# Prompt attention: tokens on the partitions for the weighted values, 1/sum applied by VectorE, and a rolled loop

### What does this kernel compute?

```python
ATT_BRANCHES = ((128, 1), (512, 4), (2048, 16))        # (window, dilation)

def attention_prompt(q, k, v):                         # [1, 1024, 8 heads, 64]
    parts = [dilated_branch_prompt(q, k, v, d, w // d) for (w, d) in ATT_BRANCHES]
    out = combine_branches(parts).astype(q.dtype)
    ...

def dilated_branch_prompt(q, k, v, dil, steps):
    ...
    s = jnp.einsum('brnqhd,brnkhd->brnhqk', qb, kw)    # masked to the window
    m = jnp.max(s, axis=-1)
    p = jnp.exp(s - m[..., None])
    l = jnp.sum(p, axis=-1)
    acc = jnp.einsum('brnhqk,brnkhd->brnqhd', p, vw)
    ...

def combine_branches(parts):
    w = jnp.exp(m - jnp.max(m, axis=0, keepdims=True))
    return jnp.sum(w[..., None] * acc, axis=0) / jnp.sum(w * l, axis=0)[..., None]
```

### What does the change do?

In the weighted values the operands change places: the transposed probabilities (128x128) are the loaded weights and the values (128x64) the moving operand, so that tokens lie on the partitions of the result. VectorE then multiplies the tile of both heads by 1/sum straight from its row sums, and the scaled identity (`share`), the multiplication by ones and the copy to `spread` go. In their place TensorE transposes each finished tile of 128x128 (`turn_out`), and ScalarE copies it to its place (`copy_out`). The two turns become a hardware loop (`Fori`) on TensorE, VectorE and ScalarE: the values' address and the values waited for depend on the loop's register, and a number of waits are followed by an increment of a semaphore that nothing waits for (`settled`).

```diff
-        shares = at(word, 2, P); word += 2 * P
-        spread = at(word, 2, P); word += 2 * P
+        out_tok = at(word, 2, P); word += 2 * P
...
+        settled = {e: sem(f"settled_{e}") for e in ("pe", "act", "dve")}
...
         @block.tensor
         def _(pe):
-            for turns in range(H // 2 // PAIRS):
+            with pe.Fori(0, H // 2 // PAIRS) as turns:
                 def scores(n):
                     ...
                     if n % (2 * TT) == 0:
                         pe.wait_ge(pair_staged, turns * (2 * PAIRS) + 2 * pair + 2)
+                        pe.sem_inc(settled["pe"], 1)
                     pe.wait_ge(scores_read, turns * BLOCKS + n + 1)
+                    pe.sem_inc(settled["pe"], 1)
...
                 def values(n):
                     pe.wait_ge(piece_copied, turns * PIECES + before[n + 1] + SPARE)
+                    pe.sem_inc(settled["pe"], 1)
                     pe.wait_ge(out_copied, turns * TILES + n // 2 + 1)
+                    pe.sem_inc(settled["pe"], 1)
                     for k in range(i + 1):
-                        last = pe.matmul(psum[64 * half:64 * half + 64, 6 + n // 2 % 2, 0:P],
-                                         at(V0 + k * 512 + turns * (PAIRS * P) + pair * P + 64 * half, 64),
+                        last = pe.matmul(psum[:, 6 + n // 2 % 2, 64 * half:64 * half + 64],
                                          turned[:, n % 2, k * P:(k + 1) * P],
+                                         arena[:, bass.ds(V0 + k * 512 + turns * (PAIRS * P) + pair * P + 64 * half, 64)],
                                          start=k == 0, stop=k == i)
-                    pe.wait_ge(share_ready, turns * BLOCKS + n + 1)
-                    pe.matmul(psum[64 * half:64 * half + 64, 6 + n // 2 % 2, P:2 * P], m["ones"][:, 0:64],
-                              shares[:, n % 2, :], start=True, stop=True).then_inc(values_ready, 1)
+                    last.then_inc(values_ready, 1)
+                def turn_out(t):
+                    pe.wait_ge(out_scaled, turns * TILES + t + 1)
+                    pe.transpose(psum[:, 6 + t % 2, P:2 * P], out_tok[:, t % 2, :], m["ident"]).then_inc(out_turned, 1)
                 scores(0)
                 for n in range(BLOCKS):
                     ...
                         values(n - 1)
+                    if n >= 3 and n % 2 == 1:
+                        turn_out(n // 2 - 1)
                 values(BLOCKS - 1)
+                turn_out(TILES - 1)
...
         @block.vector
         def _(dve):
-            for turns in range(H // 2 // PAIRS):
+            with dve.Fori(0, H // 2 // PAIRS) as turns:
                 def add_bias(n):
                     dve.wait_ge(scores_ready, turns * BLOCKS + n + 1)
+                    dve.sem_inc(settled["dve"], 1)
                     dve.wait_ge(piece_copied, turns * PIECES + SPARE + (before[n - 1] if n else -pieces[-1]))
+                    dve.sem_inc(settled["dve"], 1)
...
-                def share(n):
-                    dve.wait_ge(exp_ready, turns * BLOCKS + n + 1)
-                    dve.wait_ge(values_ready, turns * BLOCKS + n + 1)
-                    dve.reciprocal(inv[:, n // 2 % 2, n % 2:n % 2 + 1], total[:, n // 2 % 2, n % 2:n % 2 + 1])
+                def scale_out(t):
+                    dve.wait_ge(values_ready, turns * BLOCKS + 2 * t + 4)
+                    dve.sem_inc(settled["dve"], 1)
+                    dve.reciprocal(inv[:, t % 2, :], total[:, t % 2, :])
                     dve.drain()
-                    dve.tensor_scalar(shares[:, n % 2, :], m["ident"], inv[:, n // 2 % 2, n % 2:n % 2 + 1], None,
-                                      ALU.mult).then_inc(share_ready, 1)
-                def scale_out(t):
-                    dve.wait_ge(values_ready, turns * BLOCKS + 2 * t + 4)
-                    dve.tensor_copy(spread[:, t % 2, :], psum[:, 6 + t % 2, P:2 * P])
-                    dve.drain()
-                    dve.tensor_tensor(at(XT0 + i * P + pair * T + turns * (PAIRS * T), P), psum[:, 6 + t % 2, 0:P],
-                                      spread[:, t % 2, :], ALU.mult).then_inc(out_copied, 1)
+                    dve.tensor_tensor(out_tok[:, t % 2, :].rearrange("p (h d) -> p h d", h=2),
+                                      psum[:, 6 + t % 2, 0:P].rearrange("p (h d) -> p h d", h=2),
+                                      inv[:, t % 2, :].unsqueeze(2).broadcast_to([P, 2, 64]),
+                                      ALU.mult).then_inc(out_scaled, 1)
...
         @block.scalar
         def _(act):
-            for turns in range(H // 2 // PAIRS):
+            with act.Fori(0, H // 2 // PAIRS) as turns:
...
                 def copy_pieces(n):
                     act.wait_ge(values_ready, turns * BLOCKS + n + 1)
+                    act.sem_inc(settled["act"], 1)
...
+                def copy_out(t):
+                    act.wait_ge(out_turned, turns * TILES + t + 1)
+                    act.sem_inc(settled["act"], 1)
+                    act.copy(arena[:, bass.ds(XT0 + i * P + pair * T + turns * (PAIRS * T), P)],
+                             psum[:, 6 + t % 2, P:2 * P]).then_inc(out_copied, 1)
                 for n in range(BLOCKS):
                     exps(n)
                     if n >= 1:
                         copy_pieces(n - 1)
+                    if n >= 4 and n % 2 == 0:
+                        copy_out(n // 2 - 2)
                 copy_pieces(BLOCKS - 1)
+                copy_out(TILES - 2)
+                copy_out(TILES - 1)
```

More of the change, by code:

```diff
@@ L408, in attend_prompt @@
 def attend_prompt(nc, x, m, kv_out, windows_shifted):
-    psum, at = m["psum"], m["at"]
+    psum, at, arena = m["psum"], m["at"], m["arena"]
     with ExitStack() as c:
@@ L435, in attend_prompt @@
         values_ready = sem("values_ready")
-        share_ready = sem("share_ready")
+        out_scaled = sem("out_scaled")
+        out_turned = sem("out_turned")
         out_copied = sem("out_copied")
+        settled = {e: sem(f"settled_{e}") for e in ("pe", "act", "dve")}
         block = c.enter_context(nc.Block())
@@ L537, in add_bias @@
                                       ALU.mult).then_inc(max_ready, 1)
-                def share(n):
-                    dve.wait_ge(exp_ready, turns * BLOCKS + n + 1)
-                    dve.wait_ge(values_ready, turns * BLOCKS + n + 1)
-                    dve.reciprocal(inv[:, n // 2 % 2, n % 2:n % 2 + 1], total[:, n // 2 % 2, n % 2:n % 2 + 1])
+                def scale_out(t):
+                    dve.wait_ge(values_ready, turns * BLOCKS + 2 * t + 4)
+                    dve.sem_inc(settled["dve"], 1)
+                    dve.reciprocal(inv[:, t % 2, :], total[:, t % 2, :])
                     dve.drain()
-                    dve.tensor_scalar(shares[:, n % 2, :], m["ident"], inv[:, n // 2 % 2, n % 2:n % 2 + 1], None,
-                                      ALU.mult).then_inc(share_ready, 1)
-                def scale_out(t):
-                    pair, i = divmod(t, TT)
-                    dve.wait_ge(values_ready, turns * BLOCKS + 2 * t + 4)
-                    dve.tensor_copy(spread[:, t % 2, :], psum[:, 6 + t % 2, P:2 * P])
-                    dve.drain()
-                    dve.tensor_tensor(at(XT0 + i * P + pair * T + turns * (PAIRS * T), P), psum[:, 6 + t % 2, 0:P],
-                                      spread[:, t % 2, :], ALU.mult).then_inc(out_copied, 1)
+                    dve.tensor_tensor(out_tok[:, t % 2, :].rearrange("p (h d) -> p h d", h=2),
+                                      psum[:, 6 + t % 2, 0:P].rearrange("p (h d) -> p h d", h=2),
+                                      inv[:, t % 2, :].unsqueeze(2).broadcast_to([P, 2, 64]),
+                                      ALU.mult).then_inc(out_scaled, 1)
                 for n in range(BLOCKS):
                     add_bias(n)
-                    if n >= 1:
-                        share(n - 1)
                     if n >= 3 and n % 2 == 1:
                         scale_out(n // 2 - 1)
-                share(BLOCKS - 1)
                 scale_out(TILES - 1)
@@ L586, in copy_pieces @@
                                  psum[:, 4 + (before[n] + b) % 2, 0:e - s]).then_inc(piece_copied, 1)
+                def copy_out(t):
+                    pair, i = divmod(t, TT)
+                    act.wait_ge(out_turned, turns * TILES + t + 1)
+                    act.sem_inc(settled["act"], 1)
+                    act.copy(arena[:, bass.ds(XT0 + i * P + pair * T + turns * (PAIRS * T), P)],
+                             psum[:, 6 + t % 2, P:2 * P]).then_inc(out_copied, 1)
                 for n in range(BLOCKS):
```

### What did one profiled run look like?

The page is one execution under the profiler, slowest core; times in us unless marked ns, Lnnn a source line. Parts: engine busy times, 40 slices in busy tenths (PEclk is TensorE's granted clock), DMA queues, the critical chain, the costliest instruction groups (busy, mean ns, idle before and its releaser), DMA issues. The chain is left out here.

```text
span 3673.5 us, 54562 instructions
## 1 busy us (share of the span) xinstructions
PE 3401.6 (93%) x20465; PEld 2070.5 (56%) x20465; DVE 2558.3 (70%) x5313; ACT 1301.6 (35%) x2564; POOL 1039.7 (28%) x1082
## 2 busy tenths in 40 slices
PE   7999898869699989899999999999799999999998
PEld 4668564258345655455656556565455555555554
DVE  4221343143322349999999999997888888888887
ACT  3000343132011012357677666673322222222222
POOL 0000000000000000378899998994211111111110
PEclk9999789965699999999999999999899999999998
DMA  3220933560321234387887877879987887788874
GB/s 139 95 111 16 336 114 123 212 209 1 129 74 51 86 111 171 139 252 255 280 291 275 284 269 276 285 276 357 349 296 292 297 294 288 292 294 299 294 285 157
DMA packets 210414, 794.75 MB, mean 216 GB/s; under 512 B 33504, under 2 KB 92000, under 8 KB 166144
## 3 DMA queue, kind: packets, MB, share of 16 engines
q1 hardware_dynamic: 173312, 523.16, 39.3%
q0 software_dynamic: 36864, 268.45, 20.7%
HBM read 660.86 MB, written 197.66 MB: 234 GB/s over the span
## 5 line engine op out<-in xcount | busy, mean ns | idle before, releaser
L1593 PE MATMUL psum<-arena 128*128 128x400 f16 x6144 | 1095.0, 336 | 49.2 <-DVE arena L1641 48.6
L1950 PE MATMUL psum<-arena 128*128 128x400 f16 x6144 | 1048.8, 332 | 27.7 <-DVE arena L1996 27.7
L1950 PEld LDWEIGHTS psum<-arena 128*128 128x128 f16 x6144 | 596.3, 97 | 480.2 <-DVE arena L1996 28.1
L1593 PEld LDWEIGHTS psum<-arena 128*128 128x128 f16 x6144 | 596.5, 99 | 476.1 <-DVE arena L1641 58.5
L1565 POOL TENSOR_SCALAR arena<-arena 128x128 f16<-128x128 f16 x800 | 712.9, 905 | 47.2 <-DVEq L1771 26.3
L115 POOL DMA_INDIRECT arena<-in_experts,arena x256 | 306.8, 1198 | 1176.9 <-DVE arena L148 1080.6
L134 ACT ACTIVATE arena<-arena 128x1 f32<-128x1 f32 x256 | 51.6, 202 | 925.9 <-DVE arena L127 925.9
L148 DVE SCALAR_TENSOR_TENSOR arena<-arena 128x1024 f32<-128x1024 f32 x256 | 331.1, 1293 | 19.5 <-issue 3.3
L2003 DVE TENSOR_TENSOR arena<-arena,psum 128x800 f32<-128x800 f32 x256 | 252.0, 984 | 107.0 <-PE psum L1950 107.0
L127 DVE CUSTOM_DVE_ANT_0 arena<-arena 128x1024 f32<-128x1024 f32 x256 | 311.1, 1218 | 18.3 <-DMA arena<-in_experts,arena 17.2
L1822 ACT ACTIVATE arena<-arena 128x128 f16<-128x128 f16 x800 | 245.0, 388 | 87.2 <-DVE arena L1779 87.0
(11 more groups left out here) (235 smaller groups left out, 3748.5 us busy)
## 6 DMA issues: line engine op xcount, KB each, us to landing
arena<-in_u_feat SPq DMA_DIRECT2D x128, 512.0 KB, 6.7
arena<-in_experts SPq DMA_DIRECT2D x128, 512.0 KB, 5.4
scratch_acts<-arena SPq DMA_DIRECT2D x128, 400.0 KB, 4.4
arena<-scratch_gates SPq DMA_DIRECT2D x32, 1600.0 KB, 8.0
arena<-scratch_acts SPq DMA_DIRECT2D x128, 400.0 KB, 6.6
scratch_gates<-arena SPq DMA_DIRECT2D x48, 1024.0 KB, 7.2
out_k_win_sample<-in_cache_k SPq DMA_DIRECT2D x32, 1022.0 KB, 28.6
out_v_win_sample<-in_cache_v SPq DMA_DIRECT2D x32, 1022.0 KB, 31.4
```

The costliest lines, as they stand in the source:

```text
L1593: last = pe.matmul(psum[:, 2 * p + k, 0:SLD], w[:, s, q, :], xs[:, q, k * SLD:(k + 1) * SLD], start=q == 0 and w is u_hi and xs is x_hi, s ...
L1950: last = pe.matmul(psum[:, 2 * (n % BANKS) + i, 0:SLD], w[:, s, k, q * P:(q + 1) * P], hs[:, s, k, i * SLD:(i + 1) * SLD], start=k == 0 an ...
```

### How fast was the old version?

| | |
|---|---|
| time, median of 3 runs | 3670.85 us (3668.94 to 3675.36) |
| profiled execution: own time | 3675.36 us |
| profiled execution: span in the trace | 3673.5 us |
| busy, PE / PEld / DVE / ACT / POOL | 3401.6 / 2070.5 / 2558.3 / 1301.6 / 1039.7 us |
| mean granted TensorE clock | 0.941 of full speed |

### Faster or slower?

Run time went up by 3.1%.

| | before | after |
|---|---|---|
| time, median | 3669.89 us (3665.40 to 3675.36) | 3784.69 us (3774.83 to 3786.13) |
| span of the profiled execution | 3673.5 us | 3775.4 us |
| mean granted TensorE clock | 0.941 | 0.908 |

The changed kernel is slower: ratio 1.0306, 95% interval 1.0284 to 1.0330, some 112 us. All of it is lost inside prompt attention. The last instruction of that stage that writes the output begins at 606.3 us before and at 714.6 us after, 108.3 us later, while the span grew by 101.9 us.

A forecast was written before the change was run, and what follows sets the result against it. The prediction took TensorE to bound the stage outside its starts. It summed -10 us (multiplications by ones less output transposes), +25 us (loop) and +2 us (registers) to +17 us, forecasting 3688 us, range 3640 to 3740 us.

The forecast's parts named there:

- TensorE bounds the stage, so its own time decides: Prompt attention outside its starts: TensorE's work follows with gaps of at most some 0.2 us; VectorE's losses are worth little.
- The values are paced by their loads, at the old rate of 0.11 us an instruction: Swapped values: 64 columns move but 128 load as weights, about 0.11 us again, so little gain.
- The multiplications by ones are worth 14 us, 10 with the output transposes taken off: 128 dropped instructions at about 0.11 us save 14 us; 32 output transposes give back about 4 us.
- The loop costs 0.4 us in each of 64 blocks, 25 us, and some 2 us for the values' registers: Waits and increments ahead of scores and values show 0.4 us a block, 25 us; value register operations add 2 us.
- The strongest way to the other side: value instructions of 0.06 us: Loads hide better, 576 value instructions take 0.06 us, gaining 29 us; registers computed ahead; about 3635 us; chance of faster 0.31.
- Slower was held to be the likeliest, at 0.52: Whole kernel: chances 0.31 faster, 0.17 within 0.2%, 0.52 slower.
- The terms that were in the sum: Multiplications by ones less output transposes -10 us, loop +25 us, values' registers +2 us: +17 us.

### Why was the prediction wrong?

The main cause of the measured +3.06% is TensorE's granted clock. With the swapped values it stays at 0.50 of full speed (1.2 GHz) through nearly all of prompt attention, where the kernel before has it at 0.96 to 1.00 (2.4 GHz) from about 410 us on but for one dip. With the changed kernel otherwise untouched, and the values made to stream 128 columns in place of 64, the clock rises again and the ratio to the kernel before falls from 1.0306 to 1.0021: that one edit gives back some 104 of the 112 us.

- *TensorE bounds the stage, so its own time decides.* The bound is right: in the changed kernel TensorE reads busy 40.00 of 40.00 us from 410 to 450 us. The price of its time is the step that failed. TensorE's durations in the sum, 0.11 us an instruction, were read at the full clock of the kernel before and carried over; that the clock could itself follow from what TensorE does was put at nothing, in the sum and in the range. In the changed kernel fourteen instructions of the values took 3.09 us in place of 1.74, and seven transposes, which the change doesn't touch, 1.76 in place of 0.98. The forecast was 3688 us (3640 to 3740); 3784.69 us were measured.
- *The values are paced by their loads, at the old rate of 0.11 us an instruction.* Right at full clock, and that is why the clock matters. In a short stretch in which the changed kernel had the full clock, 16 instructions that stream 64 columns began at 632.83 us and the next instruction at 634.66: 0.114 us each. With 128 columns behind the same loads they took 0.112 us. In the changed kernel the loads fill the time of the values: 2.00 of 2.00 us from 630 to 632 us. Halving the stream bought no time and left TensorE streaming at half its former rate while it did the values. The Trainium skill says of such a load ("TensorE: Matmul & The Clock Gate", section "LDWEIGHTS (loading the stationary operand)") that its time goes by the columns of the weights. The trace agrees that it grows with them: the median load at mostly full clock is 137 ns for 128x64 in the kernel before and 192 ns for 128x128 in the run with 128 streamed columns.
- *The multiplications by ones are worth 14 us, 10 with the output transposes taken off.* Near. Without them, and without VectorE's part of spreading 1/sum, the kernel before took 0.42% less (0.25 to 0.59%), 15 us, at a mean granted clock of 0.942 to 0.946, within the 0.939 to 0.947 of the kernel before. And of two kernels that both have the loop and the raised clock, the one with the change's other parts, at 128 streamed columns, took 3670.40 us and the one without them 3684.62 us.
- *The loop costs 0.4 us in each of 64 blocks, 25 us, and some 2 us for the values' registers.* The size was near, the place wrong. The loop alone on the kernel before cost 0.5% (0.29 to 0.70%), 11 to 26 us. But ahead of the values TensorE idled 11.9 us for issue in 58 gaps with the loop and 11.6 us in 57 gaps without it, and ahead of the scores, the start of the stage left out, 29.4 us against 29.1, so the groups of waits and increments cost nothing there. What the traces show is one gap where the loop turns, 6.57 us in place of 1.61, and a clock that comes back later behind it; over ten runs the mean granted clock was 0.938 to 0.943, against 0.939 to 0.947 in the kernel before. At half clock no cost of the loop is seen: the swap without any loop took 3778.78 us, with the same ratio of 1.0306.
- *The strongest way to the other side: value instructions of 0.06 us.* It didn't come; they kept 0.11 us at full clock, and most of them ran at half clock.
- *Slower was held to be the likeliest, at 0.52.* That the direction came true is luck: it rested on the loop, and the loss came from the clock.

One reading of the trace was off as well, without weight in the sum: the seven transposes and fourteen value instructions that it took for a block of tile 7 belong to tile 6.

The terms that were in the sum give +17 us; the run with the raised clock, which has them all, shows +7 us (ratio 1.0021, 1.0003 to 1.0038). The term that was missing is some 104 us. What gave it away beforehand was in the trace: the kernel before has half clock from 364 to 410 us and again from about 498 to 518 us, with TensorE shown as busy all the while in the second stretch, so its instructions being back to back did not by itself keep the clock up (the kernel before):
```profile
500.00:510.00 10.00, 10.00 (x27) 5.06 (x26) 3.75 (x16) 2.87 (x9) 0.00 (x0) 0.50 0.01 2
```

The Trainium skill ("TensorE: Matmul & The Clock Gate", section "Part 1: The HAM clock gate") says that half clock is the default and that activity releases it. The two levels are those of the rows here; but a row that reads busy was not enough: TensorE reads 40.00 of 40.00 us busy from 410 to 450 us in the changed kernel, at 0.50.

What stays open: which property of the narrow stream counts (the columns read, or those written to PSUM, or the time in which nothing streams while weights load) was not separated. The run with 128 columns changes all three at once. Nor was it run whether the narrow stream alone would do it in the kernel before, with its multiplications by ones.

### What carries over to other kernels?

Swapping a multiplication's operands so that the loaded side grows and the streamed side shrinks is not free even where its pace stays the same: where weights of 128x128 in float32 pace the instruction, streaming 128 columns cost no more than 64 and kept the clock, worth 104 us here. Before pricing a change to TensorE's work, look at the granted clock by stretch and ask whether the stage still earns it; a busy share of 100% doesn't say so. And where the values of two heads lie side by side, streaming both and reading only one can be the faster choice: 3670.40 us against 3784.69 here, though no gain on the kernel before.

### What did the runs show of the hardware?

That the clock can stay low in a stage that TensorE bounds, for nearly as long as the stage lasts, was not expected. In the changed kernel it rose twice, near 631 and near 709 us, each time late in the work on a pair's last two blocks, where transposes and values follow each other with few scores between or none. Near 638 us it fell again, behind short work of the first tiles with a gap of 0.57 us (the changed kernel, in stretches of 2 us):
```profile
628.00:630.00 2.00, 2.00 (x12) 2.00 (x10) 0.45 (x3) 1.27 (x4) 0.00 (x0) 0.50 0.00 0
630.00:632.00 2.00, 2.00 (x14) 2.00 (x14) 0.00 (x0) 0.28 (x1) 0.00 (x0) 0.69 0.00 0
632.00:634.00 2.00, 2.00 (x17) 1.76 (x17) 0.45 (x3) 0.58 (x3) 0.00 (x0) 1.00 0.01 4
634.00:636.00 2.00, 2.00 (x14) 1.48 (x14) 0.73 (x3) 0.33 (x3) 0.00 (x0) 1.00 0.00 0
636.00:638.00 2.00, 1.33 (x7) 0.62 (x7) 0.84 (x6) 0.92 (x4) 0.00 (x0) 1.00 0.00 0
638.00:640.00 2.00, 2.00 (x5) 0.93 (x5) 0.53 (x4) 0.86 (x3) 0.00 (x0) 0.51 0.00 0
...
708.00:710.00 2.00, 2.00 (x13) 2.00 (x11) 0.46 (x2) 0.93 (x2) 0.00 (x0) 0.57 0.00 0
710.00:712.00 2.00, 2.00 (x21) 2.00 (x20) 0.00 (x0) 0.47 (x2) 0.00 (x0) 1.00 0.00 0
```
These are the stretches with the most narrow values and the fewest wide scores, and the same work at the end of the loop's first turn, from 533 to 546 us, stayed at 0.50. So a plain count of streamed columns doesn't explain when the clock rises; the runs show that widening the stream brings the clock back, not by what rule.

The loop's turn was a second surprise: with nothing but the loop added to the kernel before, VectorE's first instruction of the second turn came 4.88 us late for issue alone, while the register operations ahead of the values in the changed kernel (46 ns, one a block) were hidden: TensorE idled 0.7 us for issue there in the whole stage.
